# Naming the logarithm-and-exponential table set, and starting the output projection inside the linear-attention stage

### What does this kernel compute?

```python
def _rmsnorm(x, g):
    y = xf * lax.rsqrt(jnp.mean(xf * xf, -1, keepdims=True) + NORM_EPS)
    return (y * g).astype(x.dtype)

def _gla_mixer(h, w_in, w_gate_up, b_gate, norm_g, w_o, s0):
    ...
    log_a = heads(jax.nn.log_sigmoid(gz) / GLA_GATE_TEMP, dk)
    o, s = _gla_recurrence(q, k, v, log_a, s0)          # chunks, with exp of summed log_a
    o = _rmsnorm(o.transpose(0, 2, 1, 3), norm_g) * jax.nn.silu(r).reshape(b, t, nh, dv)
    out = o.reshape(b, t, nv) @ w_o
    return out, s

# in each layer
x = x + _rmsnorm(mixer(_rmsnorm(x, g[0])), g[1])
x = x + _rmsnorm(conv_ffn(_rmsnorm(x, g[2])), g[3])
```

### What was edited?

The table set that holds both logarithm and exponential is loaded by name, in the front, in the linear-attention stage (at its start, and after each run of Silu) and once at the head of each tail. At the end of the linear-attention stage ScalarE casts the first two gated chunks ahead of the last head's root; VectorE makes their low parts ahead of the last normalisation, and GpSimd those of chunks 2 to 5. TensorE makes six of the eight chunks of three (block, half) results of the output projection inside the stage, in PSUM banks 0 to 2; the next stage continues the sums there.

```diff
+LOG_EXP = "natural_log_exp_and_others"
@@ front, ScalarE
-                act.preload_act_table(ACT.Ln)
+                act.preload_act_table_set(LOG_EXP)
@@ class Y
-        self.ahead = seg == 3
+        self.begun = {block: O_CHUNKS for block in O_BLOCKS} if seg == 6 else {}
@@ y_tensor_body
-            last = product(pe, ps[:, y.bank(j, False) + h, 0:HALF], [(a, part * y.kt + a) for a in range(y.kt)],
+            a0 = y.begun.get((m, h), 0)
+            last = product(pe, ps[:, y.bank(j, False) + h, 0:HALF], [(a, part * y.kt + a) for a in range(a0, y.kt)],
...
-                           lambda a: (y.hi[:, a, COLS[h]], y.lo[:, a, COLS[h]]), part == 0, part == y.parts - 1)
+                           lambda a: (y.hi[:, a, COLS[h]], y.lo[:, a, COLS[h]]), part == 0 and a0 == 0,
+                           part == y.parts - 1)
@@ y_scalar_tail
-    act.preload_act_table(ACT.Ln)
+    act.preload_act_table_set(LOG_EXP)
     for j in range(y.per):
         tail_square(core, y, act, 0, j)
     log_variance(core, y, act, 0, 0)
     root_from_log(core, y, act, 0, 0)
-    act.preload_act_table(ACT.Ln)
     cast(0)
...
     root_from_log(core, y, act, 0, 1)
     if y.pre is not None:
-        act.preload_act_table(ACT.Ln)
         cast(3)
@@
+O_BLOCKS = ((0, 0), (0, 1), (1, 0))
+O_CHUNKS = 6
@@ gla_tensor, after the last head
+    gla_tensor_out(core, g, pe)
+
+
+def gla_tensor_out(core, g, pe):
+
+    pe.wait_ge(g.r_taken, KD + 1)
+    for j, half in O_BLOCKS:
+        weights_ready(core, pe, core.starts[6] + j)
+        w_hi, w_lo = block_hi(core, j, P), block_lo(core, j, P)
+        for a in range(O_CHUNKS):
+            if (j, half) == (0, 0):
+                pe.wait_ge(g.g_hi, a + 1)
+                if a < 2:
+                    pe.wait_ge(g.g_lo_dve, a + 1)
+                else:
+                    pe.wait_ge(g.g_lo_pool, a - 1)
+            x_hi, x_lo = g.moving(a, COLS[half])
+            out = core.ps[:, 2 * j + half, 0:HALF]
+            pe.matmul(out, w_hi[:, a, :], x_hi, start=(a == 0), stop=False)
+            pe.matmul(out, w_lo[:, a, :], x_hi, start=False, stop=False)
+            pe.matmul(out, w_hi[:, a, :], x_lo, start=False, stop=False)
@@ gla_scalar
+    def gated_head(m):
+        if m < 6:
+            act.wait_ge(g.gated, m + 1)
+        else:
+            act.wait_ge(g.last_gated, m - 5)
+        act.copy(core.hhi[:, m, :], g.r[:, m, :]).then_inc(g.g_hi, 1)
+
     late_heads(core, act)
+    act.preload_act_table_set(LOG_EXP)
...
         cast(m)
+    act.preload_act_table_set(LOG_EXP)
     decay(0)
...
                 act.activation(g.r[:, 7, COLS[half]], ps[:, bank, 0:HALF], ACT.Silu).then_inc(g.r_taken, 1)
+            act.preload_act_table_set(LOG_EXP)
         if not last:
             cast(v_slot(h + 1))
             cast(v_slot(h + 1) + 1)
-        else:
-            inverse_root_of_head(h)
-            cast(r_slot(7))
-    for m in range(KD):
-        if m < 6:
-            act.wait_ge(g.gated, m + 1)
-        else:
-            act.wait_ge(g.last_gated, m - 5)
-        act.copy(core.hhi[:, m, :], g.r[:, m, :]).then_inc(g.g_hi, 1)
+    for m in range(2):
+        gated_head(m)
+    inverse_root_of_head(GH - 1)
+    cast(r_slot(7))
+    for m in range(2, KD):
+        gated_head(m)
@@ gla_vector
+    def gated_rest(m):
+        dve.wait_ge(g.g_hi, m + 1)
+        dve.tensor_tensor(core.hlo[:, m, :], g.r[:, m, :], core.hhi[:, m, :], ALU.subtract).then_inc(g.g_lo_dve, 1)
+    for m in range(2):
+        gated_rest(m)
     normalize(GH - 1)
...
-    for m in range(5, KD):
-        dve.wait_ge(g.g_hi, m + 1)
-        dve.tensor_tensor(core.hlo[:, m, :], g.r[:, m, :], core.hhi[:, m, :], ALU.subtract).then_inc(g.g_lo_dve, 1)
+    for m in range(O_CHUNKS, KD):
+        gated_rest(m)
@@ gla_gpsimd
-    for m in range(5):
+    for m in range(2, O_CHUNKS):
         pool.wait_ge(g.g_hi, m + 1)
```

### Where does the old version spend its time?

One profiled execution on the slowest core, in us unless ns is written; L12 is line 12 of the kernel. 1 busy time (PEld: TensorE's weight loads), 2 busy tenths in 40 slices (PEclk: granted clock), 3 DMA queues, 4 the chain that ended last, 5 costly groups with the idle time before them and its releaser, 6 DMA issues. The chain is left out here.

```text
span 1738.8 us, 34027 instructions
## 1 busy us (share of the span) xinstructions
PE 1569.5 (90%) x13244; PEld 1269.6 (73%) x13260; DVE 777.9 (45%) x1341; ACT 621.8 (36%) x1111; POOL 599.7 (34%) x458
## 2 busy tenths in 40 slices
PE   4889967978879889999999989999877999999997
PEld 4668855756657657888888866877765888888885
DVE  2633245465554456544433243444356554443323
ACT  4433222333323344433331244435435433333222
POOL 3023300111110426555553325323143655555330
PEclk9799986989889999999999999999989999999999
DMA  9522145311112421333343212433221233334311
GB/s 218 156 63 83 49 130 194 120 50 49 48 49 86 122 61 49 109 97 93 91 130 89 83 49 69 122 101 126 79 73 49 61 98 96 97 101 124 94 39 52
DMA packets 227445, 158.64 MB, mean 91 GB/s; under 512 B 12810, under 2 KB 221354, under 8 KB 227010
## 3 DMA queue, kind: packets, MB, share of 16 engines
q1 hardware_dynamic: 225484, 151.48, 29.5%
q0 software_dynamic: 1856, 5.70, 1.5%
HBM read 146.46 MB, written 19.02 MB: 95 GB/s over the span
## 5 line engine op out<-in xcount | busy, mean ns | idle before, releaser
L282 POOL TENSOR_TENSOR wlo<-wst,whi 128x1024 bf16<-128x1024 f32 (+1 forms) x180 | 418.2, 2327 | 518.2 <-ACT whi L271 518.2
L298 PE MATMUL ps<-hhi,whi 128*128 128x272 f16 x1760 | 492.7, 280 | 21.0 <-PEq L184 21.0
L299 PE MATMUL ps<-hlo,whi 128*128 128x272 bf16 x1760 | 492.6, 280 | 0.0
L300 PE MATMUL ps<-hhi,wlo 128*128 128x272 f16 x1760 | 492.6, 280 | 0.0
L271 ACT CAST whi<-wst 128x1024 f16<-128x1024 f32 (+1 forms) x180 | 197.3, 1103 | 188.5 <-PE ps L300 177.6
L298 PEld LDWEIGHTS ps<-hhi,whi 128*128 128x128 f16 x1760 | 172.6, 98 | 55.5 <-issue 22.3
L299 PEld LDWEIGHTS ps<-hlo,whi 128*128 128x128 f16 x1760 | 172.6, 98 | 33.9
L298 PE MATMUL ps<-g_hi,whi 128*128 128x272 f16 x704 | 196.5, 279 | 0.0
L300 PE MATMUL ps<-g_hi,wlo 128*128 128x272 f16 x704 | 196.5, 279 | 0.0
L299 PE MATMUL ps<-g_lo,whi 128*128 128x272 bf16 x704 | 196.5, 279 | 0.0
L300 PEld LDWEIGHTS ps<-hhi,wlo 128*128 128x128 bf16 x1760 | 172.7, 98 | 32.3
(11 more groups left out here) (410 smaller groups left out, 2575.5 us busy)
## 6 DMA issues: line engine op xcount, KB each, us to landing
wst<-in_ffn_w_up SPq DMA_DIRECT2D x88, 512.0 KB, 3.7
wst<-in_ffn_w_down SPq DMA_DIRECT2D x32, 704.0 KB, 4.6
wst<-in_gla_w_in SPq DMA_DIRECT2D x24, 512.0 KB, 3.7
wst<-in_nsa_w_in SPq DMA_DIRECT2D x20, 512.0 KB, 3.5
out_win_s<-in_state_win_kv SPq DMA_DIRECT2D x8, 1016.0 KB, 16.4
chunks<-in_cache_nsa_kv SPq DMA_DIRECT2D x16, 256.0 KB, 24.6
chunks<-in_cache_nsa_kv POOLq DMA_DIRECT2D x16, 256.0 KB, 21.4
wst<-in_cache_nsa_kv SPq DMA_DIRECT2D x32, 128.0 KB, 2.2
```

The costliest lines, as they stand in the source:

```text
L282: pool.tensor_tensor(core.wlo[:, k, 0:w], core.wst[:, k, 0:w], core.whi[:, k, 0:w], ALU.subtract).then_inc(core.w_lo, 1)
L298: pe.matmul(out, a_hi, b_hi, start=start and j == 0, stop=False)
L299: pe.matmul(out, a_hi, b_lo, start=False, stop=False)
L300: last = pe.matmul(out, a_lo, b_hi, start=False, stop=stop and j == n - 1)
```

### How long did it take before?

| | |
|---|---|
| median of 3 runs | 1740.3 us (1738.48 to 1742.78) |
| the profiled execution's own time | 1740.5 us |
| its span in the trace | 1738.8 us |
| TensorE matmul busy | 1569.5 us, 90% |
| VectorE busy | 777.9 us, 45% |
| ScalarE busy | 621.8 us, 36% |
| GpSimd busy | 599.7 us, 34% |
| mean granted TensorE clock | 0.945 |

### What did the forecast say?

TensorE, busy for 90% of the span, was taken to bound the kernel. Savings of 5.5 (linear-attention end), 10 (three tails), 1.3 (last tail) and 0.5 us (front) gave about 17 us: 1723 us, range 1715 to 1732.

### What happened to the run time?

The kernel now needs 1.0% less time.

The changed kernel took 1719.03 us (median of 4 runs, 1718.33 to 1727.18) against 1739.54 us before (4 runs): a ratio of 0.9897, interval 0.9879 to 0.9915, or 15 to 21 us less. That lies in the forecast range of 1715 to 1732. In the later comparisons the kernel before had a median of 1737.29 us over 19 runs; the changed kernel was not run again beside them, but against that median its gain is 18 us and not 20.5.

What follows compares the result with a forecast made beforehand.

Steps and rivals of the forecast that it cites:

- The tails' loads: In three tails making a next normalised input, three table reloads of 1.28 us each delay TensorE; removing them saves 10 us.
- the third load: In each of the three tails, the 1.28 us reload holding the casts on which TensorE waits up to 2.2 us.
- The last load on the chain that ends the run: In the last tail, one table load straight on the run's final chain; removing it saves 1.3 us.
- The end of the linear-attention stage: In TensorE's 14.26 us gap before the output projection, earlier low parts and 54 projection matmuls save net 5 to 6 us.
- The front: At the kernel's start, naming the table set adds perhaps 0.5 us of gain.
- The heads' own loads: Inside the earlier linear-attention heads, removing table loads gives nothing, since TensorE hardly waits there.

### Why was the prediction right?

The kernel got 15 to 21 us faster, and the main cause is the tails: naming the table set that holds both logarithm and exponential took the reloads out of the inverse roots on which TensorE waits. With this alone put into the kernel before, the tail after layer 1's output projection needed 31.52 us from its last first-half copy to its first normalised chunk. With the loads put back and the rest of the change kept it needed 34.10, as before the change (34.09). The difference is two loads of 1.283 us. In time, all the named tables without the new end of the linear-attention stage took 1725.91 us, and the new end without the tables 1732.55, against 1737.29 before. The two halves of the change thus gain 11.4 and 4.7 us, 16.1 together, so the larger part is the tables.

**The tails' loads, forecast at 10 us for three tails.** The mechanism held; the size is 6.5 us where it can be seen. Six kernels were traced, two with the loads in the tails and four without. On their averages the tails, up to the start of the last normalised chunk, are 2.2, 1.6 and 2.7 us shorter, 6.5 in all. The longer stretches that hold a tail are shorter by 2.8, 2.3 and 4.0 us, together 9, but they scatter by 0.6 to 2.6 us among kernels whose tails are alike, so the difference of 2.5 us isn't told from chance. The kernel before with only the tails' tables named gained 6.8 us (4 to 10.6). Two loads show to the hundredth in the tails behind the two output projections, except in one of the traces, where the second half's sums took 1.6 us longer in one tail. The step that was too simple is that both also delay the chain behind layer 0's down projection: there the first normalised chunk comes only 1.36 us sooner, one load. The other is covered by TensorE's longer blocks: VectorE's last copy of the second half, which waits for TensorE, starts 127.5 us into the stage in all six traces. What the third load, which held the casts, brought in time is inside the scatter; TensorE's longest wait there fell from 2.2 to 0.9 us.

The Trainium skill, page "ScalarE: Activation LUTs", section "Table sets: the hidden batching unit", says that this set needs one load for a logarithm and an exponential. The trace agrees: no load is left between the two, and of 39 loads 13 remain. The same page of the Trainium skill, section "What ACT_TABLE_LOAD costs", adds a drain of 1.38 us to a load of 1.283. These traces don't show the drain: from the start of the logarithm to that of the exponential it is 1.74 us with a load and 0.46 without, so 1.28 in all. The exponential already waits for the logarithm here, which may hide a drain.

**The last load on the chain that ends the run, forecast at 1.3 us.** The last stretch is 1.2 us shorter on the same averages (1.4 in the two kernels' own traces).

**The end of the linear-attention stage, forecast at 5 to 6 us.** It brought 4.5 (49.7 to 45.2 us from the last sums to the projection's fourth copy). The forecast's own terms, 1 us sooner for the other engines, 6.5 us of projection work moved ahead and 1.5 us of low clock moved with it, less 2 to 3 us that TensorE ends behind the others, add up to 6 to 7 and not to 5 to 6. The mechanism was right and two sizes were off. The other engines were done 10.3 us after the sums instead of 13.2, 2.9 us sooner, but TensorE was 6 us behind them, since 32 of its 54 early matmuls ran at about 0.23 us instead of 0.12, at the lower of the clock's two levels (1.2 GHz for 2.4), after the engine had stood still or worked in bursts. The granted clock was 0.69 of full speed from the sums to the end of the early part, and the slow matmuls lie between 1250.9 and 1261.1. The low-clock stretch is paid inside the stage, as forecast; after it the projection ran at a granted 1.00, where before it had 0.96, and was 7.7 us shorter up to that copy, against the 8 forecast. Without the early part, the stage ended 3 us sooner than before, but the projection's first 5.5 us then ran at low clock where before 3.0 had, and 1.7 us of gain was left. So 2.8 of the 4.5 us are the early projection's, in these executions.

**The front, forecast at 0.5 us.** It brought nothing that shows. The load took 1.28 us off the root, but the cast behind it starts 6.25 to 6.4 us after the root's logarithm with the load and 6.25 without, so the load was not on the path to it. The compression that follows in that stage began at 46.2 to 47.0 us in the three traces with the old load and at 46.5 to 47.6 in the three without. The two first traces differ by 4.8 us at the end of the attention. The load doesn't explain that: with the old loads in the front one trace had the clock at 0.60 between 55 and 65 us and another at 0.94, and with the named set likewise one at 0.60 and one at 0.94. Ends of the attention lay between 577.7 and 583.0 us without order by the front's code.

**The heads' own loads, forecast to bring nothing.** From the first normalised chunk of layer 0's last tail to the last sums of the linear-attention stage, kernels that kept the heads' loads took 210.5 to 211.7 us, those without 209.9 to 210.5; what is left, at most a microsecond, isn't told from chance.

Together the tails, the end of the run and the linear-attention stage make 6.5 + 1.2 + 4.5 = 12 us that the traces show, and up to 15 by the longer stretches. That the first comparison gave 20.5 us, more than the 17 forecast, is not the work of these terms. In part it is luck: the profiled execution of the changed kernel had a front and attention 4.8 us shorter than that of the kernel before. Whether its other runs had too isn't known, so 5 to 8 us of the 20.5 stay open. What decides when TensorE's clock rises was not tried.

### What carries over to other kernels?

Look in ScalarE's groups for table loads between two functions that alternate, and name one set that holds both; but count a load only where TensorE waits behind it, for 26 loads (33 us of ScalarE) brought some 8 to 11 us here. Work moved into a gap runs at the clock that the gap leaves: price it at the low rate shown by the first matmuls after such a gap, and compare what is saved behind the barrier. With runs that scatter by up to 0.8 per cent, judge a part of a change by the duration of its stage in the trace, which often repeats to hundredths, and not by the whole time; and take the shortest stretch that holds the part, for longer ones bring the scatter back.

### What was not expected of the hardware?

The same code, the first matmuls of the output projection, ran at half TensorE speed for 3.0 us after one idle stretch of 14.3 us (2.5 after another as long), for 4.8 us after 13.0 us and for 5.5 us after 11.35 us. In these four kernels, all without the early part, the projection began 11.7 to 14.7 us after the start of the last sum, yet its last slow matmul started 17.1 to 18.1 us after it: a sooner end of the stage bought mostly slow matmuls. With one execution of each, whether that holds in general stays open.

In the front the clock rose between 56 and 63 us whichever version ran. In the traces the end of the attention moved with it by up to 5 us, and the kernel with only the tails' tables spread from 1722.1 to 1736.75 us between runs; whether the clock explains all of that spread stays open. In the trace of that kernel the record grants full clock from 40 to 65 us, while its matmuls keep the slow spacing until about 61 us, so a granted clock is to be checked against the distance from one matmul to the next.
